# Weight sums of the seven-product units formed by accumulating DMAs, and the product of queries and decays on GpSimd

### Which function is being tuned?

```python
def _layer(x, w_in, w_alpha_up, b_alpha, gla_norm_g, w_pool_grp, pool_scale,
           b_merge, w_proj_a, w_proj_b, w_out, ln_g, ln_b):
    h = x @ w_in
    q, k, v, gate_a, alpha_low, pool_in, gate_b, merge_logits = jnp.split(h, IN_OFFSETS, axis=-1)
    log_alpha = jax.nn.log_sigmoid((alpha_low @ w_alpha_up + b_alpha).astype(jnp.float32)) / GATE_TAU
    ...
    o = _gla_chunked(qh, kh, vh, lah)     # scores: q_t . (k_s * exp(-|G_t - G_s|)), G = cumsum(log_alpha)
    ...
    y_b = _multiscale_pool(pool_in, w_pool_grp, pool_scale).astype(x.dtype) * jax.nn.silu(gate_b)
    ...
    merged = g_a * (y_a @ w_proj_a) + g_b * (y_b @ w_proj_b)
    y = merged @ w_out
    return _layernorm(DEEPNORM_ALPHA * x + y, ln_g, ln_b)
```

### What was edited?

The four blocks of each unit are laid out contiguously in a new input `pair_blocks` (26 x 4 blocks of 256 KB), and a DRAM tensor `sum_blocks` of the same size is added. SyncE first copies `pair_blocks` to `sum_blocks`, order `a22 a21 a11 a12`, in four DMAs of 7, 7, 6 and 6 units; they are issued in its program behind the loads of the key and value weights and ahead of the exchanges of the keys. During the first MLP GpSimd issues twelve accumulating DMAs, DRAM to DRAM, three for each group, one behind every second unit, each after a wait for the one before: `a22 += a21` and `a21 += a11`, then `a11 += a22 + a21`, then `a12 += ` that. The signs of some weights differ from before, so one activation operand is negated by ScalarE and some exits add where they subtracted. In the GLA block each weight, sum or not, is then loaded by itself, 256 KB, into one of eight buffers; the GpSimd sums are gone, and `dq` moves from VectorE to GpSimd, ahead of the low parts of each step.

```diff
+            sp.wait_ge(kv_saved, 32)
+            for first, last in SUM_GROUPS:
+                sp.dma_start(rows_of(sum_blocks, first, last, 0, 4), rows_of(pair_blocks, first, last, 0, 4)).then_inc(kv_saved, 16)
             sp.wait_ge(zeroed, 2)
             sp.wait_ge(evac["act"], 3 + BASE["k"]["act"])
             exchange(partners_k[:], T[:, 0, :])
...
+            def load_raw(n):
+
+                if n >= 8:
+                    sp.wait_ge(m_lo, USED + n - 7)
+                i, name = n // 7, weight_of(n)
+                if n == 2:
+                    sp.wait_ge(sums_made, SUM_STEPS * 16)
+                src = sum_blocks[i, SUM_BLOCKS[name]] if name in SUM_BLOCKS else pair_blocks[i, PAIR_BLOCKS[name]]
+                sp.dma_start(pair_raw[n % 8][:], src.rearrange("(p n) -> p n", p=P)).then_inc(raw_in[n % 8], 16)
...
+            def sum_step(step):
+
+                group, kind = divmod(step, 3)
+                first, last = SUM_GROUPS[group]
+                if step:
+                    pool.wait_ge(sums_made, step * 16)
+                else:
+                    pool.wait_ge(kv_saved, 32 + len(SUM_GROUPS) * 16)
+                if kind == 0:
+                    dst, src = rows_of(sum_blocks, first, last, 0, 2), rows_of(pair_blocks, first, last, 1, 3)
+                elif kind == 1:
+                    dst, src = rows_of(sum_blocks, first, last, 2, 3), rows_of(sum_blocks, first, last, 0, 1)
+                else:
+                    dst, src = rows_of(sum_blocks, first, last, 3, 4), rows_of(sum_blocks, first, last, 2, 3)
+                pool.dma_start(dst, src, accum_op=ALU.add).then_inc(sums_made, 16)
...
                             unit_weights(l, c, h)
+                            if l == 0 and h % 2 and 2 * (c - 1) + h // 2 < SUM_STEPS:
+                                sum_step(2 * (c - 1) + h // 2)
...
+            def pair_low(n):
+
+                pool.wait_ge(m_hi, USED + n + 1)
+                pool.tensor_tensor(cell_lo[n % 3][:], pair_raw[n % 8][:], cell_hi[n % 3][:], ALU.subtract).then_inc(m_lo, 1)
...
-                i, j = n // 7, n % 7
-                name = order_of(i)[j]
-                a11, a12, a21, a22 = (pair_block(i, x) for x in ("a11", "a12", "s3", "a22"))
-                if j == 0:
-                    pool.wait_ge(down_in[i % 2], (PAIRS + i // 2 + 1) * 16)
-                    pool.wait_ge(m_lo, USED + n)
-                    pool.tensor_tensor(pair_s1[:], a21, a22, ALU.add).then_inc(m_sum, 1)
-                    pool.tensor_tensor(a21, a11, a21, ALU.subtract).then_inc(m_sum, 1)
...
+            def decayed(h, step):
+
+                pool.wait_ge(g_exp, h * (STEPS + 1) + step)
+                pool.wait_ge(g_w, h * STEPS + min(step, STEPS))
+                pool.tensor_tensor(dq[:], gq[:], decs[step % 2][:], ALU.mult).then_inc(g_dq, 1)
...
             for h in range(KV):
                 for phase in range(STEPS):
+                    decayed(h, phase + 1 if phase < LEVELS else STEPS + 1)
                     for n in products_in(h, phase):
                         pair_ahead(n)
```

More of the change, by code:

```diff
@@ L242 @@
 T_SUMS = 4 * unit_of(2, 0, 0)
-SUMMED = T_SUMS + 4
 COPIED, READ = copied_to(2, 0, 0), read_to(2, 0, 0)
 HIGHS, LOWS = highs_to(2, 0, 0), tiles_to(2, 0, 0)
-KV_SAVED, KV_IN, T_LOW = 160, 32, 2 * EARLY
-PAIRS, RAWS = 8, (first_raw(2, 0), first_raw(2, 1))
+KV_SAVED, KV_IN, T_LOW = 224, 32, 2 * EARLY
+RAWS = (first_raw(2, 0), first_raw(2, 1))
+SUM_BLOCKS = {"s1": 0, "s3": 1, "s2": 2, "s4": 3}
+PAIR_BLOCKS = {"a22": 0, "a21": 1, "a11": 2, "a12": 3}
+SUM_GROUPS = ((0, 7), (7, 14), (14, 20), (20, 26))
+SUM_STEPS = 3 * len(SUM_GROUPS)
 UNIT_ORDER = (UP_ORDER[1], UP_ORDER[0])
@@ L329, in build @@
 def build(nc, xT, memT, pos, wjobs, up_units, down_pairs, down_units, lru_w, alpha_w, alpha_up, pool_w, vec, const, masks, pair_masks,
-          inv_count, ln_rows, scratch, gate_tiles, ya_tiles, kv_tiles, operand_tiles, out):
+          inv_count, ln_rows, pair_blocks, sum_blocks, scratch, gate_tiles, ya_tiles, kv_tiles, operand_tiles, out):
     with ExitStack() as ctx:
@@ L525, in build @@
         t4_out_lo = [sb(f"t4_out_lo{n}", [P, 2, HALF], F32R, at) for n, at in enumerate((R_AT + 12 * KB, R_AT + 24 * KB))]
-        pair_raw = [sb("pair_raw0", [P, 2, S], F32, W_AT), sb("pair_raw1", [P, 2, S], F32, W_AT + 8 * KB)]
-        cell_at = (W_AT + 16 * KB, R_AT + 24 * KB, W_AT + 20 * KB)
+        raw_at = (R_AT + 28 * KB,) + tuple(W_AT + at * KB for at in (0, 2, 4, 6, 12, 14, 20))
+        pair_raw = [sb(f"pair_raw{k}", [P, 512], F32, at) for k, at in enumerate(raw_at)]
+        cell_at = (W_AT + 8 * KB, R_AT + 24 * KB, W_AT + 16 * KB)
         cell_hi = [sb(f"cell_hi{k}", [P, 512], F32R, at) for k, at in enumerate(cell_at)]
         cell_lo = [sb(f"cell_lo{k}", [P, 512], F32R, at + 2 * KB) for k, at in enumerate(cell_at)]
-        pair_s1 = sb("pair_s1", [P, 512], F32, R_AT + 28 * KB)
         yb = sb("yb", [P, KT, S], F32, U_AT + 32 * KB)
@@ L571, in block_of_u, with weight_of @@
             return (last_u if c and h else T)[:, row, col * HALF:(col + 1) * HALF]
[L573 to L578, removed]
+        def weight_of(n):
+            return FACTORS[order_of(n // 7)[n % 7]][0]
         def pair_operand(name, part, k):
@@ L586, in pair_operand, with rows_of @@
             return H[:, k + (0 if low else 4), slice(0, HALF) if name in ("b11", "b21", "t4") else slice(HALF, S)]
+        def rows_of(blocks, first, last, a, b):
+            return blocks[first:last, a:b].rearrange("u a (r n) -> (a r) u n", n=2048)
         def streamed_tiles(part):
@@ L670, in build @@
         g_cd, g_sq, g_ss, g_ssq, g_r, g_y = (sem("g_" + k) for k in ("cd", "sq", "ss", "ssq", "r", "y"))
-        p_in, p_m, p_pool, p_mm, p_used = sem("p_in"), sem("p_m"), sem("p_pool"), sem("p_mm"), sem("p_used")
+        p_m, p_pool, p_mm, p_used = sem("p_m"), sem("p_pool"), sem("p_mm"), sem("p_used")
         b_y = sem("b_y")
@@ L680, in build, with raw_landed @@
         c_row = [sem("c_row0"), sem("c_row1")]
+        raw_in = (*down_in, *lw_in, *shared_in, *w_loaded[2:4])
+        raw_base = (8, 8, 4, 4, 61, 61, MEM_JOBS // 4, MEM_JOBS // 4)
+        def raw_landed(n):
+            return raw_in[n % 8], (raw_base[n % 8] + n // 8 + 1) * 16
+        sums_made = sem("sums_made")
         o_tr, o_xt, o_ev, o_ag, o_sd, o_y = (
@@ L851, in load_units @@
                 sp.wait_ge(m_used, use_of(l, 0, 1, 3) + 1)
-                sp.wait_ge(kv_saved, 32 + (l + 1) * 64)
+                sp.wait_ge(kv_saved, 32 + len(SUM_GROUPS) * 16 + (l + 1) * 64)
                 load_shared(0)
@@ L898, in around_mlp @@
                 sp.wait_ge(m_lo, use_of(l, CHUNKS - 1, 2, 1) + 1)
-            def load_pair(i):
-                n = unit_job(i)
-                sp.dma_start(pair_raw[i % 2][:], wjobs[n:n + 2].rearrange("a p n -> p a n")).then_inc(down_in[i % 2], 16)
+            def load_raw(n):
[6 more added lines that the diff above has]
+                sp.dma_start(pair_raw[n % 8][:], src.rearrange("(p n) -> p n", p=P)).then_inc(raw_in[n % 8], 16)
             def load_streamed(i):
@@ L918, in around_pairs @@
                     sp.dma_start(operand_tiles[1, part], streamed_tiles(part).bitcast(F32)).then_inc(kv_saved, 16)
+                load_raw(0)
+                sp.wait_ge(w_split, START["gla"] + 3)
+                load_raw(1)
+                load_raw(2)
                 sp.wait_ge(w_split, START["gla"] + 4)
@@ L921, in around_pairs @@
                     sp.nop().then_inc(w_loaded[par], UNITS * 16)
-                load_pair(0)
+                load_raw(3)
+                load_raw(4)
                 sp.wait_ge(m_uh, HIGHS + 1)
@@ L928, in around_pairs @@
                 sp.wait_ge(job_done, START["gla"] + 4)
-                load_pair(1)
+                for n in range(5, 8):
+                    load_raw(n)
                 sp.wait_ge(kv_saved, KV_SAVED + 80)
[L931 to L936, removed]
+                for n in range(8, 7 * UNITS):
+                    load_raw(n)
+                    if n % 7 == 5 and n > 8:
+                        load_streamed(n // 7 - 1)
+                    if n == 7 * (GATE_UNIT + 2) + 6:
                         sp.wait_ge(p_mm, KV)
@@ L940, in around_pairs @@
                             sp.dma_start(ya_raw[:, 2 * h:2 * h + 2, :], ya_tiles[h]).then_inc(kv_in, 16)
[L941 to L944, removed]
+                load_streamed(UNITS - 1)
+                for par in range(2):
+                    sp.wait_ge(m_lo, USED + 7 * UNITS - 3 + 2 * par)
+                    sp.dma_start(wraw[:, par].rearrange("p a n -> p (a n)"), wjobs[START["proj_a"] + par]).then_inc(w_loaded[par], 16)
             around_mlp(0, START["q"] // 2 + 6, START["lru"])
@@ L1140, in _ @@
             pool.wait_ge(m_sum, T_SUMS + 3)
-            total(x21, x21, x22_, ALU.subtract)
+            total(x21, x22_, x21, ALU.subtract)
             split(START["gla"] + 3, START["gla"] // 2 + 1, 1, True)
@@ L1147, in _ @@
```

(69 more changed lines are left out.)

### What does the profiler show before the change?

The page is one execution under the profiler, slowest core; times in us unless marked ns, Lnnn a source line. Parts: engine busy times, 40 slices in busy tenths (PEclk is TensorE's granted clock), DMA queues, the critical chain, the costliest instruction groups (busy, mean ns, idle before and its releaser), DMA issues.

```text
span 3380.7 us, 43204 instructions
## 1 busy us (share of the span) xinstructions
PE 3268.5 (97%) x15426; PEld 2682.1 (79%) x15426; DVE 2079.7 (62%) x2598; ACT 1532.5 (45%) x2686; POOL 1699.1 (50%) x1153
## 2 busy tenths in 40 slices
PE   8999999999999999999999999999899999998999
PEld 7778878888888887777888888887677877767887
DVE  6666662854444587784375444457867768765455
ACT  6446660444444436763144455535545445333011
POOL 1121114467777730024357777775767667665340
PEclk9999999999999999999999999999999999999999
DMA  6010013323323231112232332323344434434341
GB/s 217 20 44 17 18 41 99 137 100 100 112 101 125 105 140 47 40 51 73 75 131 100 116 121 104 125 103 134 105 149 138 147 129 145 147 107 174 99 149 63
DMA packets 102446, 350.57 MB, mean 104 GB/s; under 512 B 9552, under 2 KB 14160, under 8 KB 91760
## 3 DMA queue, kind: packets, MB, share of 16 engines
q1 hardware_dynamic: 90112, 299.27, 26.1%
q10 hardware_dynamic: 12144, 48.83, 4.0%
HBM read 307.95 MB, written 38.80 MB: 103 GB/s over the span
## 4 chain that ended last, share of the span: by engine, by line
PE 74%; DVE 10%; ACT 6%; issue 4%; POOL 4%; DMA 1%; ACTq 0%; DVEq 0%; SPq 0%; POOLq 0%
PE G L1237 21%; PE AUX L1644 12%; PE G L1707 10%; PE G L1979 8%; PE G L1731 4%; PE G L2040 3%; PE G L1476 2%; PE AUX L1538 2%; PE AUX L1605 2%; PE AUX L1757 2%; POOL cell_lo L1162 1%; PE AUX L1869 1%; PE AUX L1528 1%; POOL slot_lo L1019 1%; PE G L1359 1%
## 5 line engine op out<-in xcount | busy, mean ns | idle before, releaser
L970 POOL CAST whi<-wraw 128x1024 fp32r<-128x1024 f32 (+1 forms) x69 | 70.5, 1021 | 740.5 <-PE G L1237 398.6
L1162 POOL TENSOR_TENSOR cell_lo<-pair_raw,cell_hi 128x512 fp32r<-128x512 f32 x156 | 262.4, 1689 | 163.1 <-ACT cell_hi L2837 163.1
L1237 PE MATMUL G<-Hhi,whi 128*128 128x512 f32 x720 | 295.1, 410 | 5.5 <-DVE Hlo L3403 2.7
L1237 PE MATMUL G<-Hlo,whi 128*128 128x512 f32 x720 | 281.3, 391 | 0.0
L1237 PE MATMUL G<-Hhi,wlo 128*128 128x512 f32 x720 | 281.3, 391 | 0.0
L1019 POOL TENSOR_TENSOR slot_lo<-raw_even,slot_hi 128x512 fp32r<-128x512 f32 x156 | 207.8, 1332 | 120.3 <-ACT slot_hi L2426 118.8
L1019 POOL TENSOR_TENSOR slot_lo<-raw_odd,slot_hi 128x512 fp32r<-128x512 f32 x156 | 204.4, 1314 | 102.6 <-ACT slot_hi L2426 102.6
L1979 PE MATMUL G<-Hhi,cell_hi 128*128 128x512 f32 x520 | 217.3, 418 | 36.4 <-POOL cell_lo L1162 19.2
L3627 DVE TENSOR_TENSOR X<-G,X 128x1024 f32<-128x1024 f32 x120 | 146.7, 1222 | 142.4 <-PE G L1707 142.4
L1979 PE MATMUL G<-Hhi,cell_lo 128*128 128x512 f32 x520 | 206.0, 396 | 0.0
L1979 PE MATMUL G<-Hlo,cell_hi 128*128 128x512 f32 x520 | 205.9, 396 | 0.0
(11 more groups left out here) (602 smaller groups left out, 9849.3 us busy)
## 6 DMA issues: line engine op xcount, KB each, us to landing
wraw<-wjobs SPq DMA_DIRECT2D x96, 512.0 KB, 3.6
b_hi<-operand_tiles SPq DMA_DIRECT2D x60, 512.0 KB, 6.4
b_lo<-operand_tiles SPq DMA_DIRECT2D x60, 512.0 KB, 7.2
pair_raw<-wjobs SPq DMA_DIRECT2D x26, 1024.0 KB, 4.9
Hhi<-operand_tiles SPq DMA_DIRECT2D x52, 512.0 KB, 6.0
Hlo<-operand_tiles SPq DMA_DIRECT2D x52, 512.0 KB, 7.3
raw_even<-up_units SPq DMA_DIRECT2D x14, 1024.0 KB, 4.8
raw_odd<-up_units SPq DMA_DIRECT2D x14, 1024.0 KB, 4.8
```

What stands on the lines that cost most here:

```text
L1162: pool.tensor_tensor(cell_lo[n % 3][:], pair_block(i, FACTORS[name][0]), cell_hi[n % 3][:], ALU.subtract)\
L1237: mm = pe.matmul(G[:, par if psum is None else psum, cols], w[:, par, k, :], x[:, k, cols], start=(i == 0 and j == 0), stop=(i == kt - 1 a ...
```

### What were the times without the change?

| | us |
|---|---|
| time, median of 3 (lowest to highest) | 3379.39 (3376.43 to 3382.3) |
| the profiled execution: its own time, its span | 3382.47, 3380.7 |
| PE, DVE, ACT, POOL busy over the span | 3268.5, 2079.7, 1532.5, 1699.1 |
| first MLP, 700 to 1250 us: PE busy, POOL busy | 549.30, 384.82 |
| 2300 to 2400 us: PE busy, POOL busy | 89.38, 63.28 |
| 2400 to 3000 us, three windows of 200: PE busy | 186.54, 188.98, 182.87 |
| one `dq` on VectorE, 128 x 1024, 32 of them: median | 1.468 |
| first product of queries in the window attention (L1476) on the chain | starts at 202.48 |
| queue q1 (SyncE) over the whole span | 299.27 MB in 26.1% of 16 engines' span |

### Did it help?

The edit cost 1.6% of the run time.

| | us |
|---|---|
| time before, median | 3379.4 (3376.43 to 3382.3, 4 runs) |
| time after, median | 3433.97 (3431.94 to 3438.32, 4 runs) |
| after / before | 1.0163, 95% interval 1.0146 to 1.0181 |
| the profiled execution after: its own time, its span | 3431.94, 3430.1 |

The change made the kernel 54.6 us slower by the medians; the two profiled executions lie 49.4 us apart by their spans. The head of the page after (busy us, share of the span, instructions) shows it as idle time: TensorE is busy 3273.1 us against 3268.5 before, in a span 49 us longer.

A forecast was written before the change was run, and what follows sets the result against it. The prediction took TensorE to bound the kernel nearly everywhere and summed 3379 - 22 (GpSimd waits) + 33 (stall) + 2 (clock) + 4 (accumulating DMAs) to about 3396 us; it predicted 3395 us, range 3360 to 3430.

The forecast's parts named there:

- The copies take about 80 us and what is behind them in the queue waits.: SyncE's queue before the key exchange: 27.3 MB of copies at 339 GB/s end near 228; exchange and query weights about 55 us late.
- an "if" of the forecast: SyncE's queue: if it serves in order, the key exchange and the query weights land about 55 us late.
- TensorE stands from 202.48 to about 235 us: 33 us.: Before the first MLP: TensorE waits for the late query weights, needed at 202.48, and their split; 33 us lost.
- A lower clock behind the stall: 2 us.: After TensorE's stand for the query weights: a few more us lost at a lower clock, 2 in the sum.
- The accumulating DMAs cost 4 us.: First MLP, TensorE busy 549.30 of 550 us: issuing the twelve accumulating DMAs, priced by no row, put at 4 us.
- GpSimd without the sums wins 22 us of 26.: GLA stretch: GpSimd gains about 110 us of room; 22 of 26 us waited for its low parts won.

### Why the forecast had the direction right and the size wrong

The main cause: four copies of 27.3 MB in all, put into SyncE's queue ahead of the key exchange of the window attention, held a 64 KB transfer for 52.3 us that lands in 2.0 us otherwise, and TensorE stood for 50.5 us. With the same copies issued by GpSimd the kernel took 3381.2 us instead of 3434.0, and in twelve parts on the same SyncE queue behind the query exchanges 3376.5, against 3379.4 before.

1. *The copies take about 80 us and what is behind them in the queue waits.* Right. They were forecast to end near 228 us (145 + 80 gives 225); the exchange behind them had landed at 232.4, where VectorE goes on. From 142.9 us that is 27.3 MB in 89.5 us, 305 GB/s; the mean rate of the queue before, 339, was a fair bound. Whether the queue serves in order was an "if" of the forecast, and the runs settle it: a transfer of 64 KB behind the copies in one queue took 52.3 us, one of 32 KB beside them, with the copies in GpSimd's queue, 7.0. The Trainium skill, "DMA: Bandwidth & Descriptors", section "Two DMAs through the same engine are not ordered", says that descriptors of one queue on one engine start in order; its section "Queues, rings and completion order" says that an engine takes turns between queues. Both agree with these two numbers.

2. *TensorE stands from 202.48 to about 235 us: 33 us.* This is the step that failed. The forecast asked which load TensorE needs next, took the query weights, and worked out both ends of the stall from them. TensorE stopped earlier, at 194.0, and began again later, at 244.45. What it needed first was the transposes of the projected values. Their input is a copy by ScalarE into a buffer (`T`) that the rotation of the keys uses too, and in ScalarE's program that copy stands behind the rounding of the rotated keys; both need the exchange. So the stall ended not 7 us after the copies (load, split) but 12 us after them: 6.6 us of rotation on VectorE, 4.2 us of rounding, 1.0 us of copying and the gaps between; the copies themselves ended 4 us later than forecast. The query weights, which the forecast followed, were split by GpSimd at 238.0, 6.4 us before TensorE went on. At the front the stall began 8.5 us early: for 6.5 us of it TensorE had transposes and products of the values to do in the trace before (196.0 to 202.48), and by 2.0 us the execution after ran ahead of the one before. 8.5 us at the front and 9.5 at the back are, but for rounding, the difference between 33 and 50.5. A wait for the query weights alone would have been the smaller one; the chain through VectorE, a buffer used twice and ScalarE's order made the larger one.

3. *A lower clock behind the stall: 2 us.* Near: 3.0 us. The granted clock was 0.55 on average from 194 to 244 us. The first matmuls of the products after it took 0.63 us each instead of 0.39, the lower of the two levels (1.2 GHz); from 250.5 us they took 0.42 and less. From the first transpose of the values to the first product of the queries TensorE took 9.3 us where the same matmuls took 6.3 before. The first MLP began 52.9 us late: 50.5 of stall and 3.0 of clock, less the 2.0 by which this execution was ahead; 1.4 us are not placed.

4. *The accumulating DMAs cost 4 us.* They cost 7 in the first MLP: in the changed kernel it took 589.3 us with them and 582.2 without, against 582.4 before. It was not their issue on GpSimd (12.1 us in twelve pieces, hidden), which the forecast priced, but loads of the streamed operand that landed in up to 15.2 us instead of 9.1.

5. *GpSimd without the sums wins 22 us of 26.* The mechanism was right, the term 11.2 us too large, the second largest miss: the waits for low parts fell from 19.7 and 6.1 us to 1.1 and 1.2. But the GLA block became only 10.8 us shorter, because the new order of SyncE's loads, which the forecast put at nothing, brought a wait of its own, 13.7 and 17.4 us for the streamed operand: those loads now stood behind a weight block whose buffer came free too late. With these loads one weight block earlier the GLA block was 27.4 us shorter than before, 5 more than forecast (the kernel took 3416.3 us instead of 3434.0). A wait of 11.1 us for ScalarE at its opening, which the kernel before did not have, stood in that kernel too; what brought it was not tried. With the copies in parts as well the kernel took 3360.9 us, 0.6% below the kernel before (ratio 0.9939, 95% interval 0.9921 to 0.9957). So the gain that was looked for is there; the changed kernel gave it away mainly at two places in SyncE's program. The accumulating DMAs are still paid in the faster kernel: its first MLP is 6.8 us longer than before. The move of `dq` has no part in it: with `dq` on VectorE and all else the same it took 3362.1 us.

The sum with the measured terms: +50.5 (stall) + 3.0 (clock) - 2.0 (head start of this execution) + 1.4 (not placed) + 6.9 (accumulating DMAs) - 10.8 (GLA block) + 0.4 = 49.4 us, the distance of the two profiled spans. The forecast had 33 + 2 + 4 - 22 = 17; all its misses of size went the same way. The medians are 5.2 us further apart than the profiled executions, of which the one before (3382.47 us) lies above its median and the one after (3431.94 us) below.

### What carries over to other kernels?

A bulk transfer belongs behind, or in small parts between, the small transfers of the same queue that somebody waits for; its price was here not its share of the bandwidth (an exchange in 7.0 us) but the time until the queue was empty again (52.3 us). To find who pays, follow the late transfer to its consumer and then along that consumer's program: the order of that program, and a buffer that is used twice, hand the delay to work that never reads the late data, and that work can be what TensorE needs first. When a load is split into more pieces, look again at every other load issued from the same program: a wait for a free buffer ahead of it can now decide when it starts.

### What did the runs show of the hardware that was not expected?

- The issuing engine stood too: SyncE needed 36.38 us to issue four copies of 27.3 MB in all, and 21.63 us to issue one 64 KB exchange behind them, where such an issue takes 0.57 us. Issued in twelve parts, each after the one before had landed, a copy took SyncE 0.61 to 0.65 us.
- DRAM to DRAM, an accumulating DMA of 3584 KB landed in 24.0 us in the changed kernel, about 153 GB/s; a plain copy of the same size in 13.9 us when issued in parts by SyncE (264 GB/s). Plain copies of 3584 KB issued by GpSimd two at a time landed in 20.0 and 20.4 us (medians of the two pairs). No run has one plain copy alone on GpSimd's queue, so what accumulation by itself adds is not settled.
